# Half of the attention-branch products of a hybrid decoder step moved from the merge into the stage that makes the RWKV factors

## The chip, the cores and the metric

One Trainium2 chip (trn2), one of its cores. The program is one launch of a hand-written kernel. The metric is the device time of one execution in microseconds; the time before is the median of three runs. All data is float32. In the rows the engines are PE (TensorE, matrix products; PEld are its weight loads), DVE (VectorE), ACT (ScalarE), POOL (GpSimd) and SP (SyncE, which here only issues DMA transfers).

## The reference, cut to what matters

```
h = rms_norm(x, norm1_g) @ w_in                  # 1088 rows: 16 meta + 1024 prompt + 64 sample
p_r, p_a, g_r, g_a = split_cols(h)
y_r = rwkv7_branch(p_r)                          # time mixing, a recurrence with state
y_a = attend(q, k, v, qi, wi, ki)                # the indexer's top 256 keys, sparse attention
merged = sigmoid(g_r) * (y_r @ w_br_rwkv) + sigmoid(g_a) * (y_a @ w_br_attn)
x = x + merged @ w_out
x = rms_norm(x + conv_ffn(rms_norm(x, norm2_g)), final_norm_g)
```

There are 1104 rows in the kernel's tiles (1040 of the prompt and 64 of the samples). The change touches the product `y_a @ w_br_attn` for the prompt's rows 0 to 735.

## The kernel before, in words

Everything is kept turned: channels lie on the 128 partitions, rows of x along the free axis. The program runs through blocks, one after the other, each with its own list of instructions for every engine: the attention projection, the prompt's attention with the RWKV and gate projections, the scores of the samples (which end in `SC_dram`), `rwkv_factors`, `rwkv_chunks` and `tail`. A block ends when all of its engines have.

`rwkv_factors` (L1025) has two loops of 12 steps, `u` = 0 to 11, over (part of the rows, tile of 128 channels); the parts are 384, 384 and 336 rows wide. The first loop makes the decay and the rate: two products on PE (L1096, L1098), two sigmoids on ACT (L1136, L1142), a scan on DVE (L1188). After step 5, PE also sums squares of the key from the tile `SQ` into the bank `PC` (L1087, `sq_done`). Between the loops DVE bounds the sums (`bounded`), ACT takes the root, DVE inverts it (L1197, `inverted`), and only then does PE go on. In each step of the second loop PE makes three products: `back` (L1110), which DVE needs at the head of its step, `g` (L1114), which ACT copies out (L1156), and `bonus` of step u - 2 (L1079). DVE does nine operations in a step, L1206 first and `value(u - 2)` (L1178) last. SP loads at the block's start what the block needs: PM (three loads of 2208 KB), masks and small tiles (L1061 to L1070).

`rwkv_chunks` is the recurrence; SP loads in it, ahead of time, what the start of `tail` needs.

`tail` (L1807) goes over three column groups g of W3 = 368 rows each. In a group:
- **the merge**: 16 products `branch(g, u)` with t = u // 2 and j = u % 2 (L2032, j = 0 for RWKV and j = 1 for attention), each of 4 matmuls, into three banks in turn. DVE waits for the product and for the gate (a sigmoid on ACT, L2303) and does one multiplication for j = 0 (L2401), a multiplication and an addition for j = 1 (L2404, L2406); `merged` counts them;
- **the output projection**: 8 tiles of 8 matmuls (L2044) that read all of the merged tiles; DVE adds x (L2414);
- a norm: `scale` on DVE (L2432, L2437);
- **up**: 22 steps f, two products of 8 matmuls each (L2070), read out by ACT (`read_a`, L2246 to L2250; `read_b`, L2266), convolved and gated on POOL for group 0 and for the first 12 steps of group 1, on DVE after that;
- **down**: 8 tiles of 22 matmuls (L2086), and a second norm.

One float32 matmul of the code is two MATMUL records in the trace, and two weight loads.

SP brings the operands of the merge in this order for each t: the weights `WM` (two slots, L1913, after the product two steps back), gate 2t, gate 2t + 1 (four slots, L1920; gate u goes out once merge u - 4 is done). After the last gate of group 0 come nine small loads for later stages (L1972 to L1974), and only then the weights of the output projection.

DVE also does the selection of the sample's keys: 96 **steps** (`steps(a, b)` in `topk`, L2375 on), a third of them each MAX8, FIND_INDEX8 and MATCH_REPLACE8 over 4100 columns. They are written out by hand between the operations that PE waits for: `steps(a, b)` does the steps a to b - 1. After step 95 DVE makes the list of keys (`lists`), for which POOL moves data in two places: in step f = 3 of up in group 1 POOL waits for `listed` (L2354), in f = 4 for `keyed`. POOL does not go on to its convolutions of f = 4 and 5 before that. Its order there is:

```
for f in range(BY_POOL):
    conv_add(pool, 1, f)
    if f:
        gate_up(pool, 1, f - 1)
    if f == LISTED:
        pool.wait_ge(listed, 1)
```

ACT runs `read_a(f)`, `curve(f - 1)`, `read_b(f)` in order; `curve(f)` needs the convolution of f, and `read_b(f)` needs `ht_done` of gate_up(f - 2). PE writes a new product into a bank once ACT has read the one three products back.

## Time and profile before

| what | value |
|---|---|
| median of 3 runs | 2811.62 us (2800.56 to 2815.71) |
| the profiled execution, its own time | 2805.33 us |
| its span, first to last instruction | 2803.5 us |
| PE busy | 2648.9 us, 94% of the span |
| DVE / ACT / POOL busy | 1512.3 / 808.6 / 278.5 us |
| mean granted clock of PE, as a share of full speed | 0.966 |
| DMA moved | 278.69 MB, mean 99 GB/s |

The span is 1.8 us shorter than the execution's time; what lies around it is outside the program. A MATMUL record of PE overlaps its neighbours, so PE's pace is read from the starts of a run of matmuls and not from the length of one. PEclk is the clock that PE was granted as a share of 2.4 GHz: 1.00 is 2.4 GHz, 0.50 is 1.2 GHz.

### The profile page before, as it was taken

Reading aid. Unit: us, or ns where it says so; the run is one execution under the profiler, and the core shown is the slowest. Engines: PE = TensorE matmul, PEld = TensorE weight load, DVE = VectorE, ACT = ScalarE, POOL = GpSimd, SP = SyncE. Lnnn points to the kernel's source line nnn. Section 1 sums busy time; section 2 is a strip of 40 time slices with the busy share of each in tenths; the row PEclk is TensorE's granted clock in tenths of the full one; section 3 lists DMA queues with packets and bytes.
Section 4 is the critical chain, followed back from the end, with each engine's and each line's share of the span. In section 5 each row is a group of like instructions: output and inputs, shape, how many; then the busy total and the mean of one; then the engine's idle time right before and its main releaser. Section 6 shows DMA issues by size and latency. Waiting matters only on the chain. (4 is left out here: it accounts for less than half of the span.)

```text
span 2803.5 us, 45325 instructions
## 1 busy us (share of the span) xinstructions
PE 2648.9 (94%) x18034; PEld 1640.9 (59%) x18034; DVE 1512.3 (54%) x2867; ACT 808.6 (29%) x1799; POOL 278.5 (10%) x321
## 2 busy tenths in 40 slices
PE   8998999999997977889799999999999999999997
PEld 5554566666654324788655666655666665566664
DVE  2115888865533447677579999868833322211101
ACT  2214322135434562111112331013345321144401
POOL 0000111000000000000001221001354420000000
PEclk9999999999998976999899999999999999999999
DMA  5101121231114240000243322443366543522322
GB/s 214 33 13 41 40 86 63 72 93 48 36 51 173 96 139 16 19 12 12 102 143 107 110 106 102 140 129 136 113 216 222 166 148 113 168 97 105 136 83 76
DMA packets 87188, 278.69 MB, mean 99 GB/s; under 512 B 18632, under 2 KB 43048, under 8 KB 74624
## 3 DMA queue, kind: packets, MB, share of 16 engines
q1 hardware_dynamic: 74944, 224.64, 23.5%
q0 software_dynamic: 12032, 51.14, 5.6%
q8 instruction: 143, 2.34, 0.3%
q14 instruction: 69, 0.57, 0.1%
HBM read 242.79 MB, written 32.16 MB: 98 GB/s over the span
## 5 line engine op out<-in xcount | busy, mean ns | idle before, releaser
L2070 PE MATMUL tl_P<-base,tl_WU 128*128 128x368 f32 x2112 | 662.0, 475 | 5.9 <-DVE base L2437 5.9
L2070 PEld LDWEIGHTS tl_P<-base,tl_WU 128*128 128x128 f32 x2112 | 402.2, 191 | 259.1 <-issue 13.0
L407 PE MATMUL dp_PS<-base,dp_W 128*128 128x368 f32 x1440 | 467.5, 477 | 0.0
L407 PEld LDWEIGHTS dp_PS<-base,dp_W 128*128 128x128 f32 x1440 | 266.7, 191 | 158.3 <-issue 10.2
L2086 PE MATMUL tl_P<-base,tl_WD 128*128 128x368 f32 x1056 | 332.1, 473 | 0.0
L2086 PEld LDWEIGHTS tl_P<-base,tl_WD 128*128 128x128 f32 x1056 | 199.0, 190 | 125.2 <-issue 4.1
L148 PE MATMUL pa_PG<-pa_W,base 128*128 128x402 f32 (+1 forms) x576 | 198.9, 505 | 7.7 <-DMA pa_W<-in_w_dsa 7.7
L706 DVE TENSOR_SCALAR_CACHE_REDUCE dp_EQ<-dp_SCORE,dp_trial 128x1024 f32<-128x1024 f32 (+1 forms) x186 | 175.9, 946 | 19.9 <-issue 1.1
L148 PEld LDWEIGHTS pa_PG<-pa_W,base 128*128 128x128 f32 (+1 forms) x576 | 107.1, 187 | 94.5 <-issue 14.1
L2378 DVE MAX8 tl_v<-arena 128x8 f32<-128x4100 f32 x32 | 141.8, 4431 | 3.4 <-issue 1.5
L2381 DVE FIND_INDEX8 tl_i<-tl_v,arena 128x8 uint32<-128x4100 f32 x32 | 141.5, 4423 | 0.0
L2384 DVE MATCH_REPLACE8 arena<-tl_v,arena 128x4100 f32<-128x4100 f32 x32 | 141.2, 4413 | 0.0
L2368 POOL DMA_INDIRECT arena<-in_cache_kv,tl_PHT x128 | 123.1, 962 | 110.0 <-PE tl_P L2137 73.9
L2032 PE MATMUL tl_P<-arena 128*128 128x368 f32 x384 | 123.2, 483 | 10.6 <-issue 5.6
L2210 ACT ACTIVATE arena<-base 128x368 f32<-128x368 f32 x44 | 22.4, 510 | 357.6 <-DVEq L2421 199.2
L2044 PE MATMUL tl_P<-base,arena 128*128 128x368 f32 x384 | 120.1, 472 | 0.8 <-issue 0.8
L2246 ACT ACTIVATE tl_T<-tl_P,arena 128x368 f32<-128x368 f32 (+1 forms) x66 | 42.3, 640 | 238.3 <-PE tl_P L2070 238.3
L2032 PEld LDWEIGHTS tl_P<-arena 128*128 128x128 f32 x384 | 74.6, 195 | 58.6 <-issue 13.3
L2184 DVE TENSOR_TENSOR base<-tl_T 128x304 f32<-128x304 f32 x22 | 10.5, 476 | 171.9 <-ACTq L2258 171.9
L2044 PEld LDWEIGHTS tl_P<-base,arena 128*128 128x128 f32 x384 | 72.9, 190 | 46.9 <-issue 1.4
L2420 DVE TENSOR_TENSOR base<-base,tl_P 128x368 f32<-128x368 f32 x24 | 12.9, 538 | 155.7 <-PE tl_P L2086 155.4
L784 DVE CUSTOM_DVE_ANT_0 dp_P<-dp_PS,dp_SCORE 128x1024 f32<-128x1024 f32 (+7 forms) x64 | 48.5, 758 | 66.7 <-PE dp_PS L457 59.2
(391 smaller groups left out, 3480.9 us busy)
## 6 DMA issues: line engine op xcount, KB each, us to landing
tl_WU<-in_wu SPq DMA_DIRECT2D x66, 1024.0 KB, 4.8
tl_WD<-in_wd SPq DMA_DIRECT2D x48, 704.0 KB, 4.0
dp_W<-in_w_rw SPq DMA_DIRECT2D x15, 1024.0 KB, 4.9
arena<-in_wb SPq DMA_DIRECT2D x24, 512.0 KB, 3.7
arena<-in_wo SPq DMA_DIRECT2D x24, 512.0 KB, 3.6
gates<-dp_PX SPq DMA_DIRECT2D x16, 552.0 KB, 3.6
arena<-gates SPq DMA_DIRECT2D x48, 184.0 KB, 3.8
PM_dram<-dp_PMT SPq DMA_DIRECT2D x14, 552.0 KB, 2.7
```

Of the source, the lines that this page charges most:

```text
L148: last = pe.matmul(PG[0:n, c, 0:NC4], xT[:, k, r:r + n], W[:, c, k, :], start=k == 0, stop=k == KD - 1)
L407: last = pe.matmul(bank(f)[:, 0:w], W[:, t // 2 % 2, k, 128 * (t % 2):128 * (t % 2) + 128], xT[:, k, c:c + w], start=k == 0, stop=k == KD - 1)
L706: dve.tensor_scalar(EQ[0:n, 0:m], scored_of(j), values(n, x), None, op, ALU.add, accum_out=result[0:n, x:x + 1])
L784: dve.tensor_tensor_reduce(out=P[0:n, s, 0:m], in0=scores_of(u)[0:n, 0:m], in1=mask, scale=1.0, scalar=-3.4e38, op0=ALU.add, op1=ALU.max, ...
L2032: last = pe.matmul(out[:, 0:W], WM[:, i % 2, o:o + 128], YT[:, j, k, :], start=k == 0, stop=k == 3)
L2044: last = pe.matmul(out[:, 0:W], WM[:, i % 2, 128 * k:128 * k + 128], MT[:, k, :], start=k == 0, stop=k == KD - 1)
L2070: last = pe.matmul(out[:, 0:W], WU[:, i % 2, o:o + 128], XN[:, k, :], start=k == 0, stop=k == KD - 1)
L2086: last = pe.matmul(out[:, 0:W], WD[:, i % 3, 128 * e:128 * e + 128], HT[:, f, :], start=f == 0, stop=f == NF - 1)
L2368: pool.indirect_dma_start(out=KV[:, n % 16, t, :], out_offset=None, in_=I["cache_kv"], in_offset=bass.IndirectOffsetOnAxis(ap=PHT[:, 64 * ...
L2378: dve.max(v8[:, :], SC)
L2381: dve.max_index(i8[:, :], v8[:, :], SC)
L2384: dve.match_replace(SC, v8[:, :], SC, TAKEN)
```

## The change

The 16 attention products of the column groups 0 and 1 (j = 1 in the merge) are made in `rwkv_factors`, tile by tile: t = i // 2 and g = i % 2 for product i. Their weights come from `in_wb` into a new tile WA (two slots of 256 KB), their moving operand YA (1472 KB) from `ya_dram` into the memory of `SQ`, once the squares are summed. EARLY = 4 of them stand between the two loops, ahead of the first `back`; one more stands at the end of each of the 12 steps of the second loop. They use the banks PX (new) and PC. ACT copies each into one of two slots BR, and SP sends it to a new scratch `br_dram` (184 KB each). The block waits for the last of these. In the merge of groups 0 and 1 PE makes the 8 RWKV products alone, `WM` carries half of its bytes (256 KB), and DVE reads the attention product from SBUF (BR, two slots), where SP has brought it; its load stands between the two gates of a t. Group 2 is as before. The selection steps are spread anew: none in the merges; in the output projection seven in group 0 (as before) and five in group 1 (three before); 51 in up of group 0 (as before), 19 in down of group 0 (16 before); the last 14 after the norm of group 1 (11 before).

```
 rwkv_factors:
+    EARLY = 2 * KD - NV
+        YA = SQ[...][:, 0:8 * W3]; BR = SQ[...][:, 8 * W3:10 * W3]
+        WA = sb("WA", [128, 2, 512])
...
 @block.sync
+                load_branch(0)
+                load_branch(1)
+                sp.wait_ge(sq_done, 1)
+                sp.dma_start(YA, ya_dram[:, :, 0:2 * W3]).then_inc(ya_in, 16)
+                for i in range(2 * KD):
+                    t, g = i // 2, i % 2
+                    if g == 1 and t + 2 < KD:
+                        load_branch(t + 2)
+                    sp.wait_ge(branch_kept, i + 1)
+                    sp.dma_start(br_dram[t][:, W3 * g:W3 * g + W3], BR[:, i % 2, :]).then_inc(branch_out[i % 2], 16)
+                for i in range(2):
+                    sp.wait_ge(branch_out[i], 16 * KD)
...
 @block.tensor
+                def branch(i):
+                    t, g = i // 2, i % 2
+                    if g == 0:
+                        pe.wait_ge(wa_in[t % 2], 16 * (t // 2 + 1))
+                    if i == 0:
+                        pe.wait_ge(ya_in, 16)
+                    if i >= 2:
+                        pe.wait_ge(branch_kept, i - 1)
+                    elif i == 1:
+                        pe.wait_ge(bounded, 1)
+                    for k in range(4):
+                        last = pe.matmul(PY[i % 2][:, 0:W3], WA[:, t % 2, 128 * k:128 * k + 128],
+                                         YA[:, k, W3 * g:W3 * g + W3], start=k == 0, stop=k == 3)
+                    last.then_inc(branched, 1)
...
+                for i in range(EARLY):
+                    branch(i)
                 pe.wait_ge(small_in, 16 * 3)
...
                     if u >= 2:
                         bonus(u - 2)
+                    branch(EARLY + u)
...
 @block.scalar
+                def keep_branch(i):
+                    act.wait_ge(branched, i + 1)
+                    if i == 0:
+                        act.wait_ge(sq_done, 1)
+                    if i >= 2:
+                        act.wait_ge(branch_out[i % 2], 16 * (i // 2))
+                    act.activation(BR[:, i % 2, :], PY[i % 2][:, 0:W3], ACT.Copy).then_inc(branch_kept, 1)
...
+                for i in range(EARLY):
+                    keep_branch(i)
...
                     if u >= 4:
                         shift(u - 4)
+                    keep_branch(EARLY + u)
 tail:
+        multiplied = lambda g, u: g == 2 or u % 2 == 0
+                def load_branch(g, t):
+                    i = KD * g + t
+                    if i < 2:
+                        return
+                    sp.wait_ge(merged, 16 * ((i - 2) // KD) + 2 * ((i - 2) % KD) + 2)
+                    sp.dma_start(BR[:, i % 2, :], br_dram[t][:, col(g)]).then_inc(br_in[i % 2], 16)
...
                             load_gate(16 * g + 2 * t)
+                            if g < 2:
+                                load_branch(g, t)
                         load_gate(16 * g + 2 * t + 1)
...
 @block.vector
-                        if u % 4 == 3:
-                            if g == 0:
-                                steps(u // 4, u // 4 + 1)
-                            if g == 1:
-                                steps(78 + u // 4, 79 + u // 4)
...
                             if g == 0:
-                                steps(4 + t, 5 + t)
-                            if g == 1 and t % 2 == 1:
-                                steps(82 + t // 2, 83 + t // 2)
+                                steps(t, t + 1)
+                            if g == 1 and 1 <= t <= 5:
+                                steps(76 + t, 77 + t)
...
                     if g == 0:
-                        steps(11, 62)
+                        steps(7, 58)
                     if g == 1:
-                        steps(85, 96)
+                        steps(82, 96)
                         lists()
...
                             if t == 0:
-                                steps(62, 64)
-                            if t < KD - 1:
-                                steps(64 + 2 * t, 66 + 2 * t)
+                                steps(58, 62)
+                            elif t < KD - 1:
+                                steps(62 + 5 * (t - 1) // 2, 62 + 5 * t // 2)
```

How the instructions stand on two engines. PE between the loops of `rwkv_factors` and in its second loop, before (rf_hback marks `back`, rf_g2 `g`, rf_ones `bonus`):

```order
L1098 MATMUL rf_P3<-base 128x336
L1110 MATMUL rf_P0<-rf_inv,rf_hback 128x384
L1114 MATMUL rf_P4<-base,rf_g2 128x384
L1110 MATMUL rf_P1<-rf_inv,rf_hback 128x384
L1114 MATMUL rf_P5<-base,rf_g2 128x384
L1110 MATMUL rf_P0<-rf_inv,rf_hback 128x384
L1114 MATMUL rf_P4<-base,rf_g2 128x384
L1079 MATMUL rf_P2<-base,rf_ones 128x384
```

The same place with the change (rf_SQ,rf_WA marks an attention product of four matmuls):

```order
L1136 MATMUL rf_P3<-base 128x336
L1108 MATMUL rf_P7<-rf_SQ,rf_WA 128x368 x4
L1108 MATMUL rf_P6<-rf_SQ,rf_WA 128x368 x4
L1108 MATMUL rf_P7<-rf_SQ,rf_WA 128x368 x4
L1108 MATMUL rf_P6<-rf_SQ,rf_WA 128x368 x4
L1150 MATMUL rf_P0<-rf_inv,rf_hback 128x384
L1154 MATMUL rf_P4<-base,rf_g2 128x384
L1108 MATMUL rf_P7<-rf_SQ,rf_WA 128x368 x4
L1150 MATMUL rf_P1<-rf_inv,rf_hback 128x384
L1154 MATMUL rf_P5<-base,rf_g2 128x384
L1108 MATMUL rf_P6<-rf_SQ,rf_WA 128x368 x4
```

Four products stand ahead of the first `back`, and one stands between the products of each step and the next `back`.

SP's transfers in the merge of group 0, before (two steps t of it):

```order
L1913 DMA arena<-in_wb 128x1024
L1920 DMA arena<-gates 128x368 x2
L1913 DMA arena<-in_wb 128x1024
L1920 DMA arena<-gates 128x368 x2
L1972 DMA tl_pti<-in_pt_query 64x64 x2
```

And with the change:

```order
L1968 DMA arena<-in_wb 128x512
L1982 DMA arena<-gates 128x368
L1975 DMA arena<-br_dram 128x368
L1982 DMA arena<-gates 128x368
L1968 DMA arena<-in_wb 128x512
```

A transfer of 184 KB is added between the two gates, and the weights are half as wide.

## Rows read from the trace of the kernel before

**Rows 1.** The page: chain that ended last, by engine
```profile
PE 41%; DVE 3%; issue 2%; DVEq 1%; POOLq 1%; DMA 1%; ACT 0%; POOL 0%; ACTq 0%
```

**Rows 2.** Windows of the factors stage: us, busy (x) of PE, PEld, DVE, ACT, POOL, PEclk, DMA, GB/s
```profile
1020.00:1026.50 6.50, 5.21 (x27) 2.01 (x24) 5.39 (x9) 5.76 (x13) 0.00 (x0) 1.00 1.05 379
1026.50:1032.00 5.50, 0.00 (x0) 0.00 (x0) 5.03 (x4) 5.36 (x8) 0.00 (x0) 0.84 0.59 211
...
1040.00:1048.00 8.00, 8.00 (x12) 3.10 (x12) 7.36 (x16) 4.16 (x9) 0.00 (x0) 0.54 0.00 0
1048.00:1056.00 8.00, 6.27 (x15) 2.36 (x14) 7.23 (x14) 4.95 (x10) 0.00 (x0) 0.89 0.00 0
1056.00:1064.00 8.00, 6.29 (x9) 2.00 (x8) 7.32 (x15) 3.54 (x8) 0.00 (x0) 0.50 0.00 0
```

**Rows 3.** DVE in the second factors loop: start, us, engine, line, operation
```profile
1033.82 0.61 DVE L1206 SCALAR_TENSOR_TENSOR arena<-arena,rf_minus,rf_P 128x384 f32<-128x384 f32 x1 [1.94 <-PE rf_P L1110]
...
1052.33 0.55 DVE L1178 TENSOR_TENSOR base<-rf_P,arena 128x384 f32<-128x384 f32 x1
...
1057.46 0.55 DVE L1178 TENSOR_TENSOR base<-rf_P,arena 128x384 f32<-128x384 f32 x1
```

**Rows 4.** PE in the second factors loop, timeline
```profile
1047.20 0.96 PE L1110 MATMUL rf_P<-rf_inv,rf_hback 32*128 32x384 f32 x2
1048.09 0.91 PE L1114 MATMUL rf_P<-base,rf_g 128*128 128x384 f32 x2
1048.84 0.81 PE L1079 MATMUL rf_P<-base,rf_ones 128*128 128x384 f32 x2
...
1053.06 0.88 PE L1079 MATMUL rf_P<-base,rf_ones 128*128 128x384 f32 x2 [1.73 <-DVEq L1179]
...
1059.73 1.64 PE L1110 MATMUL rf_P<-rf_inv,rf_hback 32*128 32x384 f32 x2
```

**Rows 5.** PE around the merge of column group 1, timeline
```profile
1831.49 7.58 PE L2032 MATMUL tl_P<-arena 128*128 128x368 f32 x24
...
1872.14 39.74 PE L2044 MATMUL tl_P<-base,arena 128*128 128x368 f32 x128
```

**Rows 6.** PE at the merge of column group 0, chain and timeline
```profile
1405.09 41.82 PE tl_P L2032 x128
...
1447.73 15.08 PE L2044 MATMUL tl_P<-base,arena 128*128 128x368 f32 x48 [0.82 <-issue]
```

**Rows 7.** PEclk around a start after idle (columns as in group 2)
```profile
1405.00:1409.00 4.00, 3.91 (x7) 2.28 (x8) 0.00 (x0) 3.23 (x5) 0.16 (x2) 0.50 0.11 24
1409.00:1411.00 2.00, 2.00 (x8) 1.28 (x7) 0.54 (x1) 0.00 (x0) 0.00 (x0) 0.96 0.00 0
```

**Rows 8.** SP in the merge of group 0, timeline
```profile
1438.80 1.16 SPq L1972 DMA_DIRECT2D tl_pti<-in_pt_query  x2
...
1443.93 9.35 SPq L1913 DMA_DIRECT2D arena<-in_wo  x3
```

**Rows 9.** Gate loads of the merge of group 0: us from issue to landing
```profile
DMA to landing us min/median/max: 2.4/3.3/4.5
```

**Rows 10.** SP and DVE inside the merge of group 1, timeline
```profile
1843.03 1.33 SPq L1920 DMA_DIRECT2D arena<-gates  x2
...
1843.39 0.54 DVE L2406 TENSOR_TENSOR base<-base,arena 128x368 f32<-128x368 f32 x1
```

**Rows 11.** The chain through the selection steps and the list, group 1
```profile
1923.32 4.41 DVE tl_i L2381 x2
...
1969.19 4.49 DVE arena L2384 x2
```

**Rows 12.** POOL and ACT beside up phase 1, timeline
```profile
1974.53 0.64 POOL L2355 DMA_DIRECT2D arena<-arena  x1 [14.99 <-DVEq L2442]
...
1979.69 0.48 ACT L2266 ACTIVATE base<-tl_P 128x368 f32<-128x368 f32 x1 [0.75 <-POOLq L2196]
...
1994.35 0.66 ACT L2246 ACTIVATE tl_T<-tl_P,arena 128x368 f32<-128x368 f32 x1 [3.72 <-PE tl_P L2070]
```

More of the change, by code:

```diff
@@ L1022, in _, with rwkv_factors @@
                 place(NR - 1)
-def rwkv_factors(nc, I, PM_dram, PM, low, F, PL, pats, pats_in, sc_sent):
+def rwkv_factors(nc, I, PM_dram, PM, low, F, PL, pats, pats_in, sc_sent, ya_dram, br_dram):
     PML, wa2, vec = low["PML"], low["wa2"], low["vec"]
@@ L1224, in _, with rwkv_chunks @@
                 value(NV - 1)
-def rwkv_chunks(nc, I, PM, F, PL, pats, pats_in, M, soon, s_out, ss_out, yr_dram, ya_dram, SC_dram, gates, ident):
+def rwkv_chunks(nc, I, PM, F, PL, pats, pats_in, M, soon, s_out, ss_out, yr_dram, br_dram, SC_dram, gates, ident):
     with ExitStack() as sc:
@@ L1312, in _ @@
                                              ).then_inc(soon["g_in"][2 * i + j], 16)
-                            if i == 0:
-                                sp.dma_start(M["YT"][:, 1], ya_dram[:, :, 0:W3]).then_inc(soon["ya_in"], 16)
+                            sp.dma_start(M["BR"][:, i, :], br_dram[i][:, 0:W3]).then_inc(soon["br_in"][i], 16)
                         for i in range(2):
@@ L1813, in merge_tiles, with tail @@
     }
-def tail(nc, I, S, M, soon, gates, yr_dram, ya_dram, v_out, conv_out, y, ident):
+def tail(nc, I, S, M, soon, gates, yr_dram, ya_dram, br_dram, v_out, conv_out, y, ident):
     W = W3
@@ L1824, in sb @@
             return sc.enter_context(nc.sbuf_tensor(f"tl_{name}", shape, dt))
-        KV, SC, VAL, IDX, YT, G, WM, XR = (M[n] for n in ("KV", "SC", "VAL", "IDX", "YT", "G", "WM", "XR"))
+        KV, SC, VAL, IDX, YT, G, WM, XR, BR = (M[n] for n in ("KV", "SC", "VAL", "IDX", "YT", "G", "WM", "XR", "BR"))
         slot256 = lambda i: M["rest"][0:64, 256 * i:256 * i + 256]
@@ L1881, in tail @@
             for n, k in (("wu_in", 2), ("wd_in", 3), ("kv_in", 4), ("y_out", 2)))
-        wm_in, g_in, xr_in, yr_in, ya_in, sc_in, sent = (
-            soon[n] for n in ("wm_in", "g_in", "xr_in", "yr_in", "ya_in", "sc_in", "sent"))
+        wm_in, br_in, g_in, xr_in, yr_in, ya_in, sc_in, sent = (
+            soon[n] for n in ("wm_in", "br_in", "g_in", "xr_in", "yr_in", "ya_in", "sc_in", "sent"))
+        multiplied = lambda g, u: g == 2 or u % 2 == 0
+        branches = lambda g, t: KD * min(g, 2) + (2 * t if g == 2 else t)
         order = []
@@ L1887, in tail @@
             if g < 3:
-                order += [("branch", g, u) for u in range(16)] + [("out", g, t) for t in range(KD)]
+                order += [("branch", g, u) for u in range(16) if multiplied(g, u)] + [("out", g, t) for t in range(KD)]
             if g:
@@ L1948, in _ @@
                     if g == 1:
-                        sp.wait_ge(branched, 16)
+                        sp.wait_ge(branched, KD)
                     if g == 2:
@@ L2020, in branch @@
                     for u in range(16):
+                        if not multiplied(g, u):
+                            continue
                         t, j = u // 2, u % 2
@@ L2397, in branch @@
                     dve.wait_ge(g_ready, i + 1)
-                    dve.wait_ge(branched, i + 1)
-                    b = bank("branch", g, u)[:, 0:W]
+                    if multiplied(g, u):
+                        dve.wait_ge(branched, branches(g, t) + j + 1)
+                        b = bank("branch", g, u)[:, 0:W]
+                    else:
+                        n = KD * g + t
+                        dve.wait_ge(br_in[n % 2], 16 * (n // 2 + 1))
+                        b = BR[:, n % 2, :]
                     if j == 0:
@@ L2404, in branch @@
                         dve.tensor_tensor(x, x, b, ALU.mult)
-                        dve.drain().then_inc(freed[use["branch", g, u] % 3], 1)
+                        if multiplied(g, u):
+                            dve.drain().then_inc(freed[use["branch", g, u] % 3], 1)
+                        else:
+                            dve.drain()
                         dve.tensor_tensor(MT[:, t, :], MT[:, t, :], x, ALU.add)
@@ L2620, in program @@
         SC = scratch("SC_dram", (128, HALF))
+        br_dram = scratch("br_dram", (KD, 128, 2 * W3))
         gates = scratch("gates", (2 * D // 128, 128, R))
@@ L2657, in program @@
             pats_in = nc.alloc_semaphore(name="pats_in")
-            rwkv_factors(nc, I, PM_dram, PM, low, F, PL, pats, pats_in, sc_sent)
-            rwkv_chunks(nc, I, PM, F, PL, pats, pats_in, M, soon, O["state_p"], O["state_s"], yr_dram, ya_dram, SC, gates,
+            rwkv_factors(nc, I, PM_dram, PM, low, F, PL, pats, pats_in, sc_sent, ya_dram, br_dram)
+            rwkv_chunks(nc, I, PM, F, PL, pats, pats_in, M, soon, O["state_p"], O["state_s"], yr_dram, br_dram, SC, gates,
                         ident)
-        tail(nc, I, S, M, soon, gates, yr_dram, ya_dram, O["v"], O["conv"], O["y"], ident)
+        tail(nc, I, S, M, soon, gates, yr_dram, ya_dram, br_dram, O["v"], O["conv"], O["y"], ident)
 def shape_constants():
```

39 lines of the change are left out of this document (25 added, 14 removed).

## Prediction

> **What bounds the kernel now.** I read the page first: PE is busy 94% of the span, and the chain that ended last is 41% PE and 3% DVE [rows 1]. So PE's work counts wherever it is dense, and the question is whether the moved work goes to a place where PE has room. I read two stretches. In the second factors loop the reader should see that DVE sets the pace: from one value(u - 2) to the next it takes 1057.46 - 1052.33 = 5.13 us [rows 3] with no wait in it, while PE waits for it (1.73 us in one place) [rows 4]. PE's clock is granted at 1.2 GHz there in most windows (0.54, 0.50) and near 2.4 GHz in one (0.89) [rows 2]. Between the loops PE is idle for 5.5 us, and the transfers still run at 211 GB/s [rows 2]. In the merges PE is the pace: in group 1 from 1831.49 to 1872.14, in group 0 from 1405.09 to 1447.73 with a pause of 0.82 us [rows 5, 6], about 5 us per pair of products.
>
> The sum is made against the profiled execution, 2805.33 us (span 2803.5 us). It lies 6.3 us under the median of the runs, 2811.62 us.
>
> **PE's amount stays the same.** In a dense run 128 records take 39.74 us [rows 5], 0.31 us each at 2.4 GHz; a product is 8 records, 2.5 us. Sixteen products, 40 us, leave the merges and come into the factors stage. The gain is what the merges really give back less what the factors stage really takes.
>
> **Term A, the factors stage: +15 us.** Its transfers come in the order of their issue: 379 GB/s to 1026.5, then 211 GB/s over 5.5 us [rows 2], which is 1.16 MB; at 400 GB/s the queue is empty at 1029.4. Behind it now stand two weight tiles (512 KB) and YA (1472 KB), 2.03 MB, 5.1 us more: 1034.5, and 1035 with the completion. The first product waits for it, and behind that product on PE stands the first `back`, for which DVE waits. Before, DVE had it at 1033.82 [rows 3]. Then come four products: 4 x 2.5 = 10.0 us at 2.4 GHz. But PE starts after 9 us of idleness; after such a start in the merge it ran at 0.50 for 4 us and then at 0.96 [rows 7]. Four us at half speed lose 2 us of work, a little less here: 1.8. So the loop starts at 1035 + 11.8 = 1046.8, DVE has its `back` 1.1 us later (0.89 us at 2.4 GHz [rows 4], and the handover) at 1047.9: 14.1 us later than 1033.82.
>
> In the loop PE then does three products of 384 columns, 0.89 + 0.75 + 0.8 us by their starts at 2.4 GHz [rows 4], and one of 2.5: 4.95 us against DVE's 5.13. The cover is DVE, and it is 0.2 us deep. ACT gets one copy of about 0.5 us more in a step; it is busy about 4 us of 8 in the loop [rows 2] and stays under DVE. The sends to `br_dram` (184 KB each) end before DVE's last two steps do, so the block's end is DVE's. I add 0.9 us for the loop's start, where ACT's copies of the four products stand ahead of its first map and exponentials. If the clock stays down, the cover is gone: rival 1.
>
> **Term B, the merge of group 0: -10 us.** PE's share of a pair falls from 5.0 to 2.5 us, but now a pair also has a loop of its own: the gate 2t + 1 may go out when pair t - 2 is merged, behind the transfer of 184 KB that is new. From then: handover 0.1; the issue of the new transfer 0.67 (two gates are issued in 1.33 [rows 10]); the gate from issue to landing 3.0, near the middle of 2.4 to 4.5 (median 3.3) [rows 9], since half of the weights' bytes ahead of it are gone; sigmoid and drain 0.65; two DVE operations of 0.54 with drains 1.35 [rows 10]. That makes 5.8 us for two pairs, 2.9 per pair. The first two pairs are there ahead of time. With T = 1405.09: product 0 ends at T + 4.8 (half clock [rows 7]), pair 1 is merged at T + 9.4, pair 5 at T + 21.0, pair 7 at T + 26.8. What decides is later: the first weights of the output projection are issued after gate 15 (T + 22.4) and the nine small loads, which take SP 1443.93 - 1438.80 = 5.1 us [rows 8]: T + 27.5, landed 3.5 us later at T + 31.0. Before, those small loads ran beside products. The first tile of the projection takes 5.0 us, and 1.8 more as PE has been idle some 8 us and starts at half clock: T + 37.8. Before, it ended at 1447.73 + 5.1 = T + 47.8. The seven selection steps in the projection are as before, one beside each tile.
>
> **Term C, the merge of group 1: -8.5 us.** The same pace; no small loads. The 19 steps in down of group 0 (three beside some tiles, 3 x 4.59 + 0.8 = 14.6 us, against PE's 14.2 per tile) make DVE's norm 0.9 us late. With that, pair 1 is merged at 1844.3 (1843.39 + 0.54 before [rows 10]), pair 5 at 1855.9, gate 15 is issued at 1857.3, the weights land at 1860.8, the first tile ends at 1867.6 with the 1.8 us of half clock; before at 1872.14 + 5.0 = 1877.1. That is -9.5. In the projection DVE now has five steps in a row of 4.6 + 1.4 us against PE's 4.95 us per tile; it falls behind by some 4.5 us and makes it up in tiles 6 and 7 but for 1.0 us.
>
> **Term D, the list in up of group 1: +6.7 us.** A selection step takes (1969.19 - 1923.32) / 10 = 4.59 us [rows 11]. Three more stand ahead of the list: 13.8 us. POOL had already waited 15.0 us for it and went on at 1974.53 [rows 12]; ACT's `read_b(5)` at 1979.69 came right behind POOL's gating [rows 12]. Now that is at 1993.45, and the bank is free at 1994.2. PE wants this bank for product a of f = 7, which ended at 1994.35 and so began at 1989.4 [rows 12]: 4.9 us of idleness, which the old order just avoided. Then half clock, 1.8 us. POOL needs about 4 us for an f against PE's 9.9 and catches up; the gathers and what follows wait for PE's f = 11 as before.
>
> **Sum:** +15.0 - 10.0 - 8.5 + 6.7 = +3.2 us: 2808.5 beside the profiled 2805.33. On the median of the runs that is 2814.8, taken as **2815 us**.
>
> **Where a rule bears on it.** The clock in [rows 2] stayed at 0.54 for eight us in which PE was busy all the time with short products. The Trainium skill, TensorE: Matmul & The Clock Gate, section "HAM oscillation — how this bites in real kernels", says that bursts with idle gaps between them fall back to half clock and that dense work keeps full clock. By the rule the loop, with PE busy 4.95 of 5.13 us, would run at full clock, and term A stays; by the row it may not. A second rule, DMA: Bandwidth & Descriptors, "Anatomy of one DMA": a transfer has a fixed cost of about 2.0 us besides its bytes. As an estimate from that page a gate would land in 2.0 + 0.5 = 2.5 us; the landing row shows 2.4 at the least, so it agrees with the row's lower end; by it the merges would give 3 us more in all.
>
> **The rivals.**
> 1. *The loop stays at 1.2 GHz* (slower). PE's step is then three products of some 1.55 us [rows 4] and one of 5.0, 9.7 us against DVE's 5.13: twelve steps make +54 us, in all 2869; with the clock down in half of the steps, 2842. For it: 0.50 to 0.54 at a PE busy 6.3 to 8 us of 8 [rows 2]. Against it: the new products are long dense runs of full width, and such a run was at 0.96 after 4 us [rows 7]; also 1.00 in 1020 to 1026.5. It decides from a PE step of 5.13 us on.
> 2. *The merges give nearly all back* (faster): a gate lands in 2.4 us and PE sets 2.5 us per pair, PE does not fall to half clock, and POOL's delay reaches PE only in part: -25 from the merges beside the +15 and +2: some -8 to -15, 2800. Against it: the small loads and the weights behind them.
> 3. *Gates land late* (4.5 us, as the row's maximum): 3.65 us per pair, B = -6, C = -4: +12, 2823. For it: 808 KB per pair now come in 2.9 us instead of 880 KB in 5.
> 4. *PE does not wait for POOL in up*: D = 0, 2808. It needs the bank free 5 us sooner than I work out.
>
> **Chances.** The forecast 0.48, rival 1 0.16, rival 2 0.10, rival 3 0.20, rival 4 0.06. 0.5% (14 us) is about what a measurement of this kernel can tell from no change. Slower by more: rival 1, a third of rival 3 and a tail of the forecast, 0.25. Faster by more: rival 2 in good part and tails, 0.12. Within: 0.63. The range leaves out the upper half of rival 1 and the best of rival 2: 2798 to 2843.
>
> **What would show it.** Right: DVE's first L1206 of the second factors loop 12 to 17 us later after the start of the block, its period still 5.1; PEclk 0.9 or more in the loop; merges of 27 to 34 us from the first product to the projection; a gap on PE in f = 7 of group 1 behind POOL. Wrong: PEclk at 0.5 in the loop; no gap at f = 7; a merge that ends PE-bound at 20 us; YA landing far from 5 us after the old loads.

## The result, and the profile after

The changed kernel takes 2820.62 us (median of 10 runs, 2813.77 to 2831.78) against 2808.02 us before (10 runs, 2800.56 to 2815.71): ratio 1.0051, 95% interval 1.004 to 1.0061. The forecast was 2815 us, in a range of 2798 to 2843, with 0.63 for a difference of less than 0.5%. The time lies in the range, and the ratio just beyond the 0.5%. But the sum said +3.2 us and the runs say +11 to +17, so the sum is off by some 9 us, three times the forecast effect. The profiled execution took 2821.16 us (span 2819.4), 15.8 us more than that of before, and I take it apart by stages. A stage begins at the first row named on the left. Starts are read to 0.1 us, so a length can be off by 0.1.

```
stage (first row of it)                         before   after   change   forecast
factors (DVE's first operation of the block)     91.0    106.8    +15.7    +15.0
chunks (PE's first operation of it)             308.2    312.9     +4.7      0
merge and projection, group 0 (L2100)            92.3     84.4     -7.9    -10.0
up and down, group 0 (L2138)                    334.1    335.0     +0.9     in the next
merge and projection, group 1 (L2100)            88.4     82.2     -6.2     -8.5 with the +0.9
up, group 1, to the first gathered page         141.3    154.2    +12.9     +6.7
the rest of group 1 (L2184 to group 2)          296.0    295.9     -0.1      0
```

The block's start itself came 4 us earlier in the profile after, ahead of anything changed. Three of the lines need reading: the factors, the two merges, and up of group 1.

**The factors stage**, windows of the profile after (columns as in [rows 2]), and PE's timeline:

```profile
1026.50:1032.00 5.50, 0.00 (x0) 0.00 (x0) 1.28 (x1) 0.00 (x0) 0.00 (x0) 0.50 0.80 304
...
1044.00:1060.00 16.00, 16.00 (x47) 8.01 (x47) 13.31 (x26) 10.71 (x21) 0.00 (x0) 1.00 0.26 82
1060.00:1076.00 16.00, 16.00 (x49) 8.48 (x48) 14.54 (x29) 8.90 (x19) 0.00 (x0) 1.00 0.23 69
1076.00:1092.00 16.00, 16.00 (x48) 8.25 (x48) 14.58 (x32) 9.34 (x21) 0.00 (x0) 1.00 0.16 52
```
```profile
1032.87 11.73 PE L1108 MATMUL rf_P<-rf_SQ,rf_WA 128*128 128x368 f32 x32 [10.90 <-DMA rf_SQ<-ya_dram]
1044.54 0.91 PE L1150 MATMUL rf_P<-rf_inv,rf_hback 32*128 32x384 f32 x2
```

PE waits 10.9 us for YA, then the four early products take 11.73 us (11.8 forecast), and only then comes the first `back`. In the loop PE is busy without a gap and its clock is granted at 2.4 GHz (1.00), where [rows 2] had 0.54, 0.89 and 0.50. DVE's timeline shows the loop's pace:

```profile
1045.60 0.61 DVE L1258 SCALAR_TENSOR_TENSOR arena<-arena,rf_minus,rf_P 128x384 f32<-128x384 f32 x1 [17.82 <-PE rf_P L1150]
...
1054.52 0.61 DVE L1258 SCALAR_TENSOR_TENSOR arena<-arena,rf_minus,rf_P 128x384 f32<-128x384 f32 x1
...
1059.64 0.61 DVE L1258 SCALAR_TENSOR_TENSOR arena<-arena,rf_minus,rf_P 128x384 f32<-128x384 f32 x1
```

From 1054.52 to 1059.64 it is 5.12 us, the 5.13 of [rows 3]: twelve products cost DVE nothing.

**The merges.** PE in the merge of group 0, then of group 1 (where [rows 5, 6] had dense rows):

```profile
1421.65 9.78 PE L2100 MATMUL tl_P<-arena 128*128 128x368 f32 x24 [4.22 <-PEq L1281]
1432.95 2.74 PE L2100 MATMUL tl_P<-arena 128*128 128x368 f32 x8 [1.52 <-DMA arena<-in_wb]
...
1453.45 18.00 PE L2112 MATMUL tl_P<-base,arena 128*128 128x368 f32 x48 [5.33 <-issue]
```
```profile
1840.99 7.99 PE L2100 MATMUL tl_P<-arena 128*128 128x368 f32 x24
1855.32 6.88 PE L2100 MATMUL tl_P<-arena 128*128 128x368 f32 x16 [6.35 <-DMA arena<-in_wb]
1862.41 2.74 PE L2100 MATMUL tl_P<-arena 128*128 128x368 f32 x8 [0.21 <-DMA arena<-in_wb]
1866.55 2.74 PE L2100 MATMUL tl_P<-arena 128*128 128x368 f32 x8 [1.40 <-DMA arena<-in_wb]
...
1873.73 11.71 PE L2112 MATMUL tl_P<-base,arena 128*128 128x368 f32 x37 [1.46 <-DMA arena<-in_wo]
```

The releaser is not a gate and not DVE but `in_wb`, the next weights. SP's and DVE's timelines of group 1 say why they are late:

```profile
1843.65 0.33 SPq L1968 DMA_DIRECT2D arena<-in_wb  x1
1849.45 0.32 SPq L1982 DMA_DIRECT2D arena<-gates  x1
1850.85 0.32 SPq L1975 DMA_DIRECT2D arena<-br_dram  x1
1851.22 0.43 SPq L1982 DMA_DIRECT2D arena<-gates  x1
1851.69 0.43 SPq L1968 DMA_DIRECT2D arena<-in_wb  x1
```
```profile
1848.77 0.53 DVE L2474 TENSOR_TENSOR base<-arena,tl_P 128x368 f32<-128x368 f32 x1
...
1850.20 0.54 DVE L2482 TENSOR_TENSOR base<-base,arena 128x368 f32<-128x368 f32 x1
```

SP issues in order. The gates of pair 2 wait for DVE's merge of pair 0, whose last operation starts at 1850.20, after the norm. The weights of pair 3 stand behind them (1851.69) although their slot had long been free, and land at 1855.3, when PE had finished three products and gone idle.

**Up of group 1.** POOL, PE and POOL again, with the waits in brackets:

```profile
1991.69 0.64 POOL L2423 DMA_DIRECT2D arena<-arena  x1 [27.18 <-DVEq L2518]
...
2061.50 1.37 POOL L2436 DMA_INDIRECT arena<-in_cache_kv,tl_PHT  x1 [1.51 <-DVEq L2563]
```
```profile
1997.55 51.40 PE L2138 MATMUL tl_P<-base,tl_WU 128*128 128x368 f32 x160 [3.21 <-ACTq L2336]
2051.30 0.33 PE L2226 MATMUL tl_P<-ident,arena 128*128 128x128 f32 x1 [2.36 <-DVEq L2544]
...
2077.36 1.94 PE L2184 MATMUL tl_P<-ident,arena 128*128 128x128 f32 x8 [5.93 <-DMA arena<-in_cache_kv,tl_PHT]
```

The same places in the profile of before:

```profile
2038.67 0.27 PE L2158 MATMUL tl_P<-ident,arena 128*128 128x128 f32 x1
...
2061.17 1.94 PE L2116 MATMUL tl_P<-ident,arena 128*128 128x128 f32 x8 [2.44 <-DMA arena<-in_cache_kv,tl_PHT]
```

POOL's wait grew from 15.0 us [rows 12] to 27.2. PE has the pause at f = 7 that was forecast, but also two others: 2.36 us at the transpose that turns the page numbers (the flip), which now waits for DVE's page comparisons (L2544), and 5.93 instead of 2.44 us at the first gathered page, since POOL's gathers now wait for DVE's PHT (L2563).

### The profile page after: what moved, and what is told of

Same layout as the page of the kernel before. It is cut to its first block and busy times, and to the rows that moved or that the text cites. A ratio compares the mean times of both kernels' runs of the same rounds, so it can differ in the third digit from the quotient of the medians.

```text
span 2819.4 us, 45403 instructions
## 1 busy us (share of the span) xinstructions
PE 2641.2 (94%) x18034; PEld 1641.6 (58%) x18034; DVE 1513.8 (54%) x2867; ACT 815.5 (29%) x1815; POOL 278.5 (10%) x321
## 5 line engine op out<-in xcount | busy, mean ns | idle before, releaser
L2452 DVE MATCH_REPLACE8 arena<-tl_v,arena 128x4100 f32<-128x4100 f32 x32 | 141.3, 4414 | 0.0
L2100 PE MATMUL tl_P<-arena 128*128 128x368 f32 x256 | 87.5, 498 | 21.5 <-DMA arena<-in_wb 11.5
L2496 DVE TENSOR_TENSOR base<-base,tl_P 128x368 f32<-128x368 f32 x24 | 12.9, 537 | 142.2 <-PE tl_P L2154 141.7
L2100 PEld LDWEIGHTS tl_P<-arena 128*128 128x128 f32 x256 | 50.2, 200 | 58.0 <-DMA arena<-in_wb 17.8
```

What stands on the lines that cost most here:

```text
L2100: last = pe.matmul(out[:, 0:W], WM[:, i % 2, o:o + 128], YT[:, j, k, :], start=k == 0, stop=k == 3)
L2452: dve.match_replace(SC, v8[:, :], SC, TAKEN)
```

## The experiments

The theory after the comparison: (1) the list has **two** consumers near the path, the bank at f = 7 and the page comparisons that lead to the gathers, and three steps of delay cost nearly their whole length; (2) the merges are short of their forecast because the weights queue on SP behind gates that wait for DVE; (3) all that the factors stage costs stands outside its loop; (4) the 4.7 us of the chunks stage are chance. Names with b_ are edits of the kernel before, with a_ of the changed one. Each result is a ratio to the kernel before on the same chip. A difference "under the changed kernel" is one of medians taken at different times, beside which the kernel before took 2807.43 to 2810.82 us; it is good to some 3 us. By the ratios these gains come out up to 3 us larger.

**b_list_late.** Ahead of the list on DVE:

```
+ for _ in range(3):
+     dve.max(v8[:, :], SC)
+     dve.drain()
  dve.tensor_scalar(IDX[64:128, :], IDX[64:128, :], float(HALF), None, ALU.add)
```

> The kernel before, with three more MAX8 operations on DVE ahead of lists(), so that POOL's list and all behind it come 13.3 us later (a MAX8 takes 4.43 us); nothing else is touched, and the three results are used by nothing. My theory from the comparison of the traces: two things are late with the list, the bank that PE waits for in up at f = 7 and DVE's 64 page comparisons, whose end PE's flip and POOL's gathers wait for; together +12 to +13 us, in the rows a PE pause of some 3 us at f = 7, one of some 2 us at the flip, and gathers that start some 7 us later. The prediction's term D: only the bank counts, +6.7 us or a little less, and the flip and the gathers stay where they were. No effect at all would say that the 12.9 us of the changed kernel's up of group 1 come from elsewhere.

Measured: 2820.26 us against 2807.43, ratio 1.006 (1.0046 to 1.0073). Up of group 1 went from 141.3 to 152.7 us, the rest of the group from 296.0 to 297.1. PE:

```profile
1996.32 52.45 PE L2070 MATMUL tl_P<-base,tl_WU 128*128 128x368 f32 x160 [4.57 <-ACTq L2268]
2050.34 0.33 PE L2158 MATMUL tl_P<-ident,arena 128*128 128x128 f32 x1 [1.58 <-DVEq L2471]
2074.92 1.94 PE L2116 MATMUL tl_P<-ident,arena 128*128 128x128 f32 x8 [4.46 <-DMA arena<-in_cache_kv,tl_PHT]
```

All three pauses are back without any other part of the change. Of 13.3 us of delay 12.4 arrive at the end of the group.

**b_pages_late.** The same three operations, but behind `keyed`, so that POOL and the bank are as before.

> The kernel before, with the three MAX8 operations behind the list's keys instead of ahead of the list: POOL gets its list as early as before, only DVE's page comparisons and what follows come 13.3 us later. My theory: the page comparisons had some 5.5 us of slack before the flip, so +7 to +8 us, with no PE pause at f = 7 and all of it at the flip and at the wait for the first gather. The prediction's term D (only the bank): 0. If it gives the same +12 to +13 as the other kernel, the bank at f = 7 costs nothing of its own, since PE waits for the gathers anyway.

Measured: 2814.4 against 2807.43, ratio 1.0028 (1.0014 to 1.0041). Up of group 1 +4.9 us, the rest +0.9. PE has no pause at f = 7:

```profile
2047.59 0.33 PE L2158 MATMUL tl_P<-ident,arena 128*128 128x128 f32 x1 [2.71 <-DVEq L2471]
2072.15 1.94 PE L2116 MATMUL tl_P<-ident,arena 128*128 128x128 f32 x8 [4.43 <-DMA arena<-in_cache_kv,tl_PHT]
```

The delay is smaller than I had meant it to be. DVE waits 4.46 us there for a DMA anyway in the kernel before, and the new operations run beside that wait. What counts is when the comparisons end. The first DVE operation behind them writes `tl_NM`; here it is in before, b_pages_late, b_list_late and the changed kernel:

```profile
2033.17 0.28 DVE L2469 TENSOR_SCALAR tl_NM<-arena 64x256 f32<-64x256 f32 x1
```
```profile
2047.63 0.28 DVE L2472 TENSOR_SCALAR tl_NM<-arena 64x256 f32<-64x256 f32 x1
```
```profile
2050.38 0.29 DVE L2472 TENSOR_SCALAR tl_NM<-arena 64x256 f32<-64x256 f32 x1
```
```profile
2051.34 0.28 DVE L2545 TENSOR_SCALAR tl_NM<-arena 64x256 f32<-64x256 f32 x1
```

Up of group 1 starts at 1919.87, 1925.92, 1922.25 and 1923.15 us in these four, so the comparisons end 113.3, 121.7, 128.1 and 128.2 us after it: 8.4, 14.8 and 14.9 us later than before. From there to the first gathered page it is 28.0 us before, and 24.5 us in **both** b_ runs (2072.15 - 2047.63 and 2074.92 - 2050.38). So the comparisons have 3.5 us of slack, and what is over that arrives whole: 8.4 - 3.5 = 4.9 and 14.8 - 3.5 = 11.3 us, against +4.9 and +11.4 measured in up; the rest of the group adds 0.9 to 1.0 in either. The bank's pause of 4.57 us at f = 7 in b_list_late therefore costs nothing of its own: without it PE would have stood that much longer at the flip. In the changed kernel the same distance is 26.0 us, 1.5 more, which no run explains.

**a_skip_round.** The changed kernel, one round of three steps less:

```
- for i in range(a, min(b, 96)):
+ for i in range(a, min(b, 93)):
      topk(i)
+ if b == 96:
+     dve.tensor_copy(VAL[:, 8 * 31:8 * 31 + 8], v8[:, :])
+     dve.tensor_copy(IDX[:, 8 * 31:8 * 31 + 8], i8[:, :])
+     dve.drain()
```

> The changed kernel without the last of the 32 rounds of the selection (MAX8, FIND_INDEX8 and MATCH_REPLACE8 left out, the values and indices of the round before are copied in their place): the list is 13.5 us earlier, as early as in the kernel before, and merges and factors stay as changed. My theory: the whole loss of 12.9 us in up of group 1 goes away, 2808 us beside the 2821 of the changed kernel, equal to the kernel before. The prediction's term D: 6.7 us go away, 2814. Rival: the later start of the norm and of the projection is what delays up, and less than 4 us go away.

Measured: 2811.78 us, ratio 1.0018 (1.0008 to 1.0027), 8.8 us under the changed kernel's median. Up of group 1 is at 141.3 us, exactly as before the change, so in the rows the full 12.9 us went. The total gave less than that and less than I expected. The profiled execution was the slowest of the ten (2819.28 us); in it the two merges and projections were 4 us slower than in the changed kernel, which I can't tie to the edit.

**b_factors.** The kernel before with the changed `rwkv_factors` and `br_dram`, whose contents nothing reads.

> The kernel before with the factors stage of the change alone: the 16 products are computed and sent to br_dram, and the merges compute them again as before (the copies in br_dram are read by nothing). Term A: +15 us in the factors stage and nothing behind it, the stage about 106.8 us long from DVE's first operation to the chunks stage, against 91.0. Rival: the 4.8 us by which the chunks stage was longer in the changed kernel come from the change (a transfer, or PE's clock behind the longer factors stage); then the sum is +20 us and the chunks stage takes 313 us here too. If the chunks stage takes about 308 us, the 4.8 us come from elsewhere or from chance.

Measured: 2829.25 us against 2807.43, ratio 1.0082 (1.0068 to 1.0096), +21.8 us. The factors stage takes 107.0 us, +15.9, as term A says. The chunks stage took 316.1 us in its profile. That looks like the rival, but b_list_late and b_pages_late, whose code is the old one up to the tail, had 313.3 and 315.9 us, and the shortest of them all was the profile of before (308.2). Over all kernels profiled it was 308.2 to 315.9 us (six with the short or refilled loop, mean 312.3) and 308.9 to 316.1 us (seven with work ahead of or behind the loop, mean 312.8). What varies is the granted clock, here in windows of two kernels from the same place in the stage (columns as in [rows 2]), first before, then b_pages_late:

```profile
1119.50:1139.50 20.00, 18.72 (x514) 16.09 (x510) 9.68 (x21) 1.25 (x4) 0.00 (x0) 0.76 0.01 3
...
1219.50:1239.50 20.00, 16.85 (x522) 15.15 (x520) 14.56 (x32) 1.75 (x4) 0.00 (x0) 0.91 0.09 29
```
```profile
1118.10:1138.10 20.00, 17.85 (x450) 15.29 (x452) 8.52 (x17) 1.54 (x4) 0.00 (x0) 0.74 0.01 3
...
1218.10:1238.10 20.00, 17.01 (x459) 15.17 (x456) 13.07 (x30) 1.75 (x4) 0.00 (x0) 0.74 0.01 2
```

The old code too runs at 0.74 in the second window in one execution and at 0.91 in the other. So a difference of 4.7 us in the stage comparison can be this scatter, but with one profile of each kernel it isn't shown to be. The rival stays open: the median of b_factors is some 6 us over its 15.9, and the lower end of its interval, +19 us, is still 3 us over it. Its five runs spread over 10 us (2823.45 to 2833.45). What speaks for chance is the changed kernel itself, whose stages without the chunks add up to +15.3 us, inside the 11 to 17 of its runs. But in a_late4 the same sum is +14 where its runs give +7, so a sum of stages from one profile is good to some 7 us only.

**a_late4.** No early products; `EARLY = 0`, in step u of the loop product u - 1, the last four behind the loop.

> The changed kernel with none of the 16 products ahead of the second factors loop: each step of the loop from its second on takes one and the last four follow the loop. Term A says that all of its 15 us stand ahead of the loop (5.1 for YA, 10 for four products, less what DVE did beside it) and that a product in a step of the loop is free, since DVE's 5.13 us cover PE's 4.95. So the loop starts as in the kernel before, some 28 us after the block's start, and what is left is the four products behind it, 10 us less the 2 to 3 us for which DVE works on, and the sends of the last to br_dram: the stage takes 99 to 103 us, against 91.0 before (93.6 by the block's first operation) and 109.3 in the changed kernel, in all -6 to -9, 2813. Rival: YA, which lands at about 31 us after the block's start, holds the loop's second step on PE by some 3 us, and PE's products at half clock hold DVE; then under -4.

Measured: 2815.83 us, ratio 1.0025 (1.0013 to 1.0036), 4.8 us under the changed kernel. The factors stage takes 101.6 us, -5.2: the loop starts as before the change (DVE's first L1266, the former L1206, 27.7 us after the block's start) and PE ends it with

```profile
1089.18 0.80 PE L1117 MATMUL rf_P<-base,rf_ones 128*128 128x336 f32 x2 [0.95 <-DVEq L1239]
1089.83 10.06 PE L1108 MATMUL rf_P<-rf_SQ,rf_WA 128*128 128x368 f32 x32
1103.84 1.25 PE L1404 MATMUL rc_P<-arena,base 64*64 64x128 f32 x16 [3.95 <-POOLq L1390]
```

Four products of 2.5 us and then 3.95 us for the last send and the block's end: behind the loop these four products cost 10.6 us over the 91.0, as nothing runs beside them. Ahead of it they cost 15.7, as PE waits for YA there besides.

**a_loop12.** Only 12 products are moved; those of output tiles 6 and 7 stay in the merges (`multiplied = lambda g, u: g == 2 or u % 2 == 0 or u // 2 >= 6`, and weights, waits and loads to match).

> The changed kernel with 12 products moved instead of 16: one beside each step of the second factors loop from the second on and the last behind it; the products of output tiles 6 and 7 stay in the merges of groups 0 and 1. Term A's reasoning gives a factors stage that costs 0 to 3 us instead of 15.8. In the merges pairs 0 to 5 go at 2.9 to 3 us and the last two at 5; PE is busy up to the projection, so that its first tile has no half clock: merge and projection take 80 to 82 us against 84.4, and 78 to 80 against 82.2. In all -15 to -20 us, 2803, under the kernel before. Rival: DVE's loop gets longer as PE runs at half clock in it (its period over 5.13 us), or the two pairs with both products cost more than the pause they replace; then over 2810.

Measured: 2807.61 us against 2807.85, ratio 0.9995 (0.9984 to 1.0007), 13 us under the changed kernel but not the 2803 that I expected. The factors stage takes 91.1 us, nothing over before: this bears out term A's reasoning, by which the loop has room for twelve products and no more. Merge and projection take 81.7 us in group 0. In group 1 they take 88.3, no gain at all over before (88.4):

```profile
1833.89 6.72 PE L2103 MATMUL tl_P<-arena 128*128 128x368 f32 x16 [6.32 <-DMA arena<-in_wb]
1840.97 2.74 PE L2103 MATMUL tl_P<-arena 128*128 128x368 f32 x8 [0.36 <-DMA arena<-in_wb]
1846.65 11.85 PE L2103 MATMUL tl_P<-arena 128*128 128x368 f32 x32 [2.94 <-DMA arena<-in_wb]
```

Six products less should save 15 us here. The three pauses for `in_wb` take 9.6 of them, and the clock after two of them more: 16 records take 6.72 us instead of 5.21, and the last 32 take 11.85 where 32 at full clock take 10.16 (a_wm_first's projection). The 78 to 80 us that I had expected there were wrong.

**a_wm_first.** Only SP's order in the changed kernel. The last turn of this loop now issues the projection's first weights, so these too go ahead of the last two gates and, in group 0, of the nine small loads (a second line leaves them out of the projection's own loop):

```
  for t in range(KD):
+     load_wm(16 * g + t + 1)
      if t:
-         load_wm(16 * g + t)
          load_gate(16 * g + 2 * t)
```

> The changed kernel with another order of SP's issues in the merges and nothing else: the weights of pair t + 1 are issued ahead of the gates of pair t, and the projection's first weights ahead of the last two gates and of the nine small loads. My theory: what the merges give back less than forecast is lost because SP issues in order and the weights stand behind a gate that waits for DVE's merge; PE waited for in_wb for 3.3 us in the merge of group 0 and for 8.2 us in that of group 1, and for the projection's weights after it. With those waits gone the gates' own loop of 2.9 us per pair is left: the merges take about 28.5 us instead of 31.9 and 28 to 29 instead of 32.7, in all -6 to -8 us, 2813. Rival, the prediction's third (gates land late and set the pace): PE's waits for in_wb only turn into waits on banks, and the gain is under 2 us. The clock at the projection's start stays at half for some 5 us in either case.

Measured: 2813.96 us, ratio 1.0016 (1.0005 to 1.0027), 6.7 us under the changed kernel. The merges take 27.0 us (31.9) and 29.8 (32.7). PE:

```profile
1441.23 5.45 PE L2101 MATMUL tl_P<-arena 128*128 128x368 f32 x16 [0.65 <-DMA arena<-in_wb]
1447.97 5.18 PE L2113 MATMUL tl_P<-base,arena 128*128 128x368 f32 x16 [1.28 <-issue]
...
1848.99 6.91 PE L2101 MATMUL tl_P<-arena 128*128 128x368 f32 x16 [3.29 <-DMA arena<-in_wb]
```

The weights were the limit, not the gates, which kept their old conditions. The two groups show different things. In group 0 the 4.8 us come from the projection's weights, issued 23.0 us after the merge's first product (1444.01 - 1420.97) and not 27.7. In group 1, where no small loads stand, the 2.9 us come from the order of weights and gates alone. A pause of 3.29 us is left there, since the weights of the fifth product still stand behind the gates of pair 2 (issued at 1842.96; the weights at 1845.21). And I was wrong that the half clock at the projection's start stays: 16 records take 5.18 us, full clock, because PE's pause ahead of them is 1.28 us now and not 5.33.

**a_steps_down.** Three more steps beside the down products of group 0, three fewer ahead of the list.

> The changed kernel with three more of the selection steps beside the down products of group 0 (three beside each tile) and so three fewer ahead of the list. The list comes 13.8 us earlier, less what the norm of group 0 gets late: three steps of 4.6 us and an addition of 0.54 are 0.2 to 0.4 us over PE's 14.2 us per tile, some 2 to 3 us by the last tile. My theory: -12.9 us in up of group 1 and +2 to +3 at the norm, -10 in all, 2811. The prediction's term D (6.7 us) would give -4, 2817.

Measured: 2826.95 us, ratio 1.0064 (1.0048 to 1.0079), 6 us slower than the changed kernel. The list gain came (142.9 us in up, 11.3 less), and more than all of it, 12.6 us, was paid at the norm of group 0:

```profile
1857.88 1.59 PE L2071 MATMUL tl_P<-arena,tl_ones 128*128 128x368 f32 x2 [13.47 <-ACT arena L2278]
```

My 2 to 3 us were wrong: DVE comes into down already behind. In the changed kernel its addition for tile 1 starts at 1764.2 us, 10.8 us after PE has ended the tile, and it makes that up in the tiles with two steps, until its norm is only 0.9 us late. Three steps more take this away, and each costs its 4.6 us nearly in full. The rest of the 6 us no stage shows.

**a_steps_before.** The changed kernel with the old places of the steps, four in each merge.

> The changed kernel with the selection steps where the kernel before has them: four in each of the merges of groups 0 and 1, and the list after the same number of them (11 behind the norm of group 1). The list comes three steps earlier, so the 12.9 us in up of group 1 go away, and the 0.9 us of the late norm. In the merges DVE has 2.3 us of work per pair besides, 18.4 us in all, and four steps of 4.6 us each make 36.8 us, against merges of 31.9 and 32.7 us: some +5 us in group 0 and +4 in group 1, with a part of it back at the projection's clock. In all -4 to -6 us, 2815. Rival: the steps fill pauses in which DVE waits for gates anyway and cost nothing, -13 us, 2808; or each step delays the gates' loop by its whole length (8 x 4.6 = 37 us, less the 14 us), +20 us or more.

Measured: 2814.52 us against 2810.82, ratio 1.002 (1.0008 to 1.0032), 6.1 us under the changed kernel. Merge and projection take 88.8 and 85.8 us (84.4 and 82.2), up 142.8. So moving the steps out of the merges won 8 us there and lost 11 at the list: taken alone, that part of the change is a loss.

**a_loop12_wm** puts a_loop12 and a_wm_first together.

> The changed kernel with 12 products moved (as in the run of that name) and the weights issued ahead of the gates (as in the run of that name), the selection steps as changed. With 12 products the merge of group 1 took 38.9 us, with pauses of 6.32, 2.94 and 0.36 us for in_wb; with the earlier issue those shrink by 7 us there and by 3 in group 0. My theory: 2807.6 - 10 = 2798. Rival (the gates' loop is the limit): 2805.

Measured: 2803.17 us against 2810.82, ratio 0.9968 (0.9956 to 0.998). Group 1's merge and projection fell from 88.3 to 83.1 us; group 0's only from 81.7 to 81.0. The ratio fell by 0.27% against a_loop12, 7.6 us, between the two theories.

**a_best** adds two selection steps to each merge, at u = 11 and u = 15, where DVE waited 4 to 5 us for PE.

> As a_loop12_wm, with two selection steps in each of the two merges, behind pair 5 and behind pair 7, where DVE waits 4 to 5 us for PE's next products: the list comes four steps (18.4 us) earlier than in the changed kernel, one step earlier than in the kernel before. My theory: the 10 to 11 us of up of group 1 go away and the steps in the merges cost under 2 us each: 2798 - 10 + 3 = 2791, 0.6% under the kernel before. Rival: the steps behind pair 5 hold the gates of pairs 6 and 7, which wait for merged, by their whole length: 2798 or more.

Measured: 2796.38 us (2791.67 to 2799.24) against 2810.82, ratio **0.9945** (0.9932 to 0.9958): faster than both kernels. Up takes 142.9 us with no pause up to the flip:

```profile
1979.58 52.41 PE L2142 MATMUL tl_P<-base,tl_WU 128*128 128x368 f32 x169
2031.83 0.27 PE L2230 MATMUL tl_P<-ident,arena 128*128 128x128 f32 x1
...
2054.34 1.69 PE L2188 MATMUL tl_P<-ident,arena 128*128 128x128 f32 x8 [2.45 <-DMA arena<-in_cache_kv,tl_PHT]
```

## Why the time was in the range and the sum was wrong

**What bounds the kernel** held: PE is 94% busy before and after, and the prices found in the rows are pauses of PE and the clock after them.

**Term A, +15.0, measured +15.7.** The mechanism is in the rows: the wait for YA (first product at 1032.87, 30.9 us after the block's start; the forecast had 1035, 29.1 after it), 11.73 us for 11.8, the loop bound by DVE at 5.13. Two sizes were off and partly cancel: YA came 1.8 us later, and the 0.9 us for ACT's copies at the loop's start isn't there (DVE's first operation of the loop comes 43.6 us after the block's start and not 27.9, and these 15.7 us are all of the stage's). a_late4 and a_loop12 confirm the mechanism: a product beside a loop step is free, four behind it cost 10.6.

**Rival 1** is refuted: 1.00 in the windows of the loop. The step is no longer broken by waits, and the clock stays. The prediction cites the Trainium skill, TensorE: Matmul & The Clock Gate, section "HAM oscillation — how this bites in real kernels", for bursts with gaps that fall back to half clock and dense work that keeps full clock; with 1.00 in the filled loop the trace agrees.

**Term B, -10.0, measured -7.9.** With T the start of the merge's first product: the issue of the projection's weights was forecast for T + 27.5 and came at T + 27.7; they landed 4.1 us later, not 3.5. The half clock lasted six us, not four:

```profile
1453.40:1459.40 6.00, 5.95 (x10) 3.49 (x11) 0.00 (x0) 0.00 (x0) 0.00 (x0) 0.50 0.08 31
1459.40:1465.00 5.60, 5.60 (x19) 3.44 (x19) 3.12 (x2) 0.51 (x1) 0.00 (x0) 1.00 0.40 123
```

These two sizes, 0.8 and 1.0 us, make nearly all of the error. PE's pause was forecast at some 8 us and was 5.33, since its products waited for `in_wb` here too; that cost nothing, as the issue behind the small loads decided the end.

**Term C, -8.5, measured -5.3 (-6.2 and +0.9).** "The same pace" is what failed. The term took a pair's loop from the gates alone and did not ask what stands behind a waiting gate on SP: the weights. a_wm_first shows it: with the weights ahead of the gates the term comes to -7.6 us (79.2 against 88.4 us, and +1.6 in up and down of group 0). Rival 3 named the direction (less from the merges), but its cause, gates that land in 4.5 us, is not what happened: they took 3.2 us in group 0 and 3.7 in group 1 by the median, where 3.0 was forecast. Rival 2 (nearly all given back) failed on what it named against itself, the small loads and the weights behind them, and on the clock. The prediction's estimate of 2.5 us for a gate, from the Trainium skill, DMA: Bandwidth & Descriptors, "Anatomy of one DMA", rests on a section about transfers that GpSimd issues; these are issued by SP. The least that a gate took in the changed kernel was 2.3 us, near the estimate, but the medians are 3.2 and 3.7, and the 3 us more did not come. In group 1 the projection started at full clock, so the 1.8 us of half clock fell there not at its start but in the merge, after the 6.35 us pause (16 records in 6.88 us instead of 5.2).

**Term D, +6.7, measured +12.9.** This is the step that made the sum wrong: "the gathers and what follows wait for PE's f = 11 as before". In the kernel before that was true by a hair. The flip waited for nothing, and POOL's gathers for its own last gating. But DVE's 64 page comparisons ended only 5.5 us ahead of the flip (2033.17 and 2038.67), and three steps of 4.6 us put them behind it. b_pages_late shows that consumer alone: comparisons that end 8.4 us late cost 5.8. b_list_late shows both: comparisons 14.8 us late cost 12.4, and all of that follows from the comparisons. The bank's part was forecast at 4.9 + 1.8. The pause came, 3.21 us in the changed kernel with 0.65 of the clock behind it, but it decided nothing: PE went on to wait for the comparisons at the flip. So the term had the wrong consumer, and not only the wrong size. Rival 4 (PE doesn't wait for POOL in up) is refuted by the pause itself.

**The sum.** With the measured terms it is +15.7 - 7.9 - 5.3 + 12.9 = +15.4 us, inside the 11 to 17 us of the runs. The errors of B, C and D are +2.1, +3.2 and +6.2, all of one sign; the two large ones are waits that I left out. That the time was still in the range owes to its width, which covers rival 3 and the milder half of rival 1, not to a right sum. There is luck in it too: the forecast adds its 3.2 us to 2811.62, the median of three runs before, while ten runs give 2808.02, so the time is off by 5.6 us where the change is off by 9.4. And all that the prediction named as a sign of being right was seen, the gap at f = 7 too; no sign looked at the page comparisons.

## What to carry to other kernels

Work moved beside a loop is free only as far as the loop has room for it: here twelve products cost nothing and the four that did not fit cost 10.6 us behind it and 15.7 ahead of it. When a result is delayed, list every consumer of it and the slack of each, for one with a few us of slack can decide the whole cost and hide what the first one takes. And on a queue that issues in order, a load must not stand behind a wait that it doesn't need: putting the weights ahead of the gates gave 7 us for two changed lines.

## What the runs showed of the hardware

The longer pauses of PE cost more than their length. After 5.33 us of idleness the projection ran six us at 1.2 GHz (0.50), 2.8 us of work lost. After 6.35 us a run of 16 records took 6.88 us instead of 5.21. After 1.28, 1.46 and 2.71 us (b_pages_late, at the flip) the clock stayed at 1.00 and nothing was lost. In between it was not the length alone: after 2.94 us (a_loop12) the next 3.35 us ran at 0.58, after 2.40 us ahead of a_skip_round's projection the next 3.2 us at 0.71, and after 2.36 us at the changed kernel's flip the clock was 1.00.

I had not expected the chunks stage, whose matrix products no edit touches, to differ by up to 8 us between kernels (308.2 to 316.1 us), by stretches in which the clock is granted at 0.74 in one execution and 0.91 or 1.00 in another. What sets the clock there is not known. A difference of 5 us in one pair of profiles is therefore weak evidence, and a stage whose code is unchanged is to be compared over several kernels before it is explained.
